# One RWKV layer of a two-layer model: receptance projection joined with its differences, key projection joined with key normalisation

## What was changed

Two pairs of stages become one stage each.

The first, `stage_receptance`, goes through the tokens in four pieces (256, 256, 256, 288). VectorE scales a piece, takes its differences and mixes it; TensorE multiplies it with all eight weight blocks, which now lie in SBUF together; ScalarE copies the sums out of a ring of four banks. The thirteen vectors come in eight transfers instead of thirteen, four on SyncE's queue and four, with the shift state, on ScalarE's. `x` is saved when the first piece is done, and the first block of the value weights is loaded into the first weight buffer when the last piece has used it. The last rows are turned behind the last product.

The second, `stage_key_projection`, goes by 24 units (8 column blocks x 3 chunks) through a ring of three banks. ScalarE copies each unit out and squares each finished block; between the products TensorE sums the heads of the block before, and from the sixth block on spreads the inverted norms. Norms are rooted and inverted in three groups (blocks 0 to 3, 4 to 6, 7). `bb` has two slots instead of eight, each free again when its store to DRAM is done.

```diff
+def stage_receptance(nc, K, I, x, h, xx, z, V, E, B, prev, O, w_r, spare_w, x_save, w_next):
+    bounds = [(g * GP, (g + 1) * GP if g < GROUPS - 1 else T) for g in range(GROUPS)]
...
         @block.sync
         def _(sp):
+            for a, b, v in src[0:4]:
+                sp.dma_start(rows[a:b, :], v).then_inc(loaded, 16)
+            for n in range(KD):
+                for dram, rs, ks in loads(n):
+                    sp.dma_start(w[n][rs, ks, :], dram).then_inc(w_loaded[n], 16)
...
+            sp.wait_ge(product, KD * (PIECES - 1) + 1)
+            sp.dma_start(w[0][:, :, :], w_next).then_inc(followed, 16)
+            sp.wait_ge(taken, 1)
             sp.dma_start(O.shift_p[0], last_row[0:1, :]).then_inc(stored, 16)
             sp.dma_start(O.shift_s[0], last_row[1:1 + NB, :]).then_inc(stored, 16)
...
         @block.tensor
         def _(pe):
+            pe.wait_ge(loaded, 16 * (len(src) + 1))
+            pe.transpose(tp, rows[:, :], K.ident[0:n_vec * KD, 0:n_vec * KD])
...
+            for p in range(PIECES):
+                a, b = bounds[p]
+                pe.wait_ge(mixed, p + 1)
+                for n in range(KD):
+                    u = p * KD + n
+                    if p == 0:
+                        pe.wait_ge(w_loaded[n], 16)
+                    if u >= RING:
+                        pe.wait_ge(evacuated, u - RING + 1)
+                    for k in range(KD):
+                        last = pe.matmul(acc[:, u % RING, 0:b - a], w[n][:, k, :], m[:, p % 2, k, 0:b - a], start=k == 0, stop=k == KD - 1)
+                    last.then_inc(product, 1)
             pe.wait_ge(picked, 2)
             for k in range(KD):
                 last = pe.transpose(tr[:, k, :], ends[:, k, :], K.ident[:, :])
             last.then_inc(turned, 1)
...
+        @block.scalar
+        def _(act):
+            act.dma_start(state[:, :], I.state_shift[0]).then_inc(loaded, 16)
+            for a, b, v in src[4:]:
+                act.dma_start(rows[a:b, :], v).then_inc(loaded, 16)
+            act.wait_ge(turned, 1)
+            act.activation(V[:, :, :].rearrange("p j k -> p (j k)"), tp, ACT.Copy)
...
+                    act.activation(z[:, n, a:b], acc[:, u % RING, 0:b - a], ACT.Copy).then_inc(evacuated, 1)
+                    if u == KD - 1:
+                        act.dma_start(x_save, x[:, :, :]).then_inc(kept, 16)
+            act.wait_ge(turned, 2)
+            act.activation(last_row[:, :], tr[:, :, :].rearrange("p k n -> p (k n)"), ACT.Copy).then_inc(taken, 1)
...
         @block.vector
         def _(dve):
+            for p in range(PIECES):
+                a, b = bounds[p]
+                for k in range(KD):
+                    at = p * GW
+                    last = dve.scalar_tensor_tensor(out=h[:, k, a:a + GP], in0=x[:, k, at:at + GP], scalar=K.gain[:, k:k + 1],
+                                                    in1=K.rstd[:, at:at + GP], op0=ALU.mult, op1=ALU.mult)
...
+                last = dve.tensor_tensor(xx[:, :, lo:a + GP], h[:, :, lo - 1:a + GP - 1], h[:, :, lo:a + GP], ALU.subtract)
+                if p == 0:
+                    dve.wait_ge(vectors_taken, 1)
...
+                if p >= 2:
+                    dve.wait_ge(product, KD * (p - 1))
+                for k in range(KD):
+                    last = dve.scalar_tensor_tensor(out=m[:, p % 2, k, 0:b - a], in0=xx[:, k, a:b], scalar=V[:, 0, k:k + 1], in1=h[:, k, a:b],
+                                                    op0=ALU.mult, op1=ALU.add)
+                last.then_inc(mixed, 1)
...
-def stage_keys(nc, K, V, E, B, k_, a_, kk, bb, kf, S):
+def stage_key_projection(nc, K, V, E, B, m, h, xx, z, x, w_k, first, spare_rows, S):
+    RING = 3
+    GROUP_OF = (0, 0, 0, 0, 1, 1, 1, 2)
+    GROUP_END = (4, 7, 8)
+    units = [(n, c) for n in range(KD) for c in range(NCH)]
...
         @block.sync
+            def store_kf(half):
+                ks = slice(half * 4, half * 4 + 4)
+                sp.wait_ge(kf_made, 4 * half + 4)
                 sp.dma_start(S.kf[:, ks, :], kf[:, ks, :]).then_inc(stored, 16)
+            def store_removed(k):
+                sp.wait_ge(kk_made, k + 1)
+                sp.dma_start(S.kk[:, k, :], kk[:, k, :]).then_inc(stored, 16)
+                sp.wait_ge(bb_made, 2 * k + 2)
+                sp.dma_start(S.bb[:, k, :], bb[:, k % 2, :]).then_inc(bb_stored[k % 2], 16)
...
+            store_kf(0)
+            for k in range(KD):
+                store_removed(k)
+                if k == 4:
+                    store_kf(1)
...
         @block.tensor
+            def sums(k):
+                pe.wait_ge(squared, k + 1)
+                if k in GROUP_END[:-1]:
+                    pe.wait_ge(rooted, GROUP_OF[k])
+                sums_of_heads(pe, E, total, k, kk[:, k, :]).then_inc(summed, 1)
+            def spread_norm(k):
+                pe.wait_ge(inverted, 2 * GROUP_OF[k] + 2)
+                if k >= 1:
+                    pe.wait_ge(kk_made, k)
+                spread_over_heads(pe, B, spread, k, norm[GROUP_OF[k]]).then_inc(spread_made, 1)
...
+            for u, (n, c) in enumerate(units):
+                if c == 0:
+                    pe.wait_ge(w_loaded[n % 2], 16 * (n // 2 + 1))
+                if u >= RING:
+                    pe.wait_ge(taken, u - RING + 1)
+                for k in range(KD):
+                    if n == 0:
+                        lead.mixed_part(pe, c, k)
+                    last = pe.matmul(acc[:, u % RING, 0:CW], w[n % 2][:, k, :], m[:, k, c * CW:(c + 1) * CW], start=k == 0, stop=k == KD - 1)
+                last.then_inc(product, 1)
+                if n >= 1 and c == 0:
+                    sums(n - 1)
+                if n in (5, 6) and c >= 1:
+                    spread_norm(2 * (n - 5) + c - 1)
+                if n == 6 and c == 0:
+                    turn(0)
+                if n == 7 and c == 1:
+                    spread_norm(4)
+            sums(KD - 1)
+            spread_norm(5)
+            spread_norm(6)
+            spread_norm(7)
+            for n in range(1, 6):
+                turn(n)
...
         @block.vector
+            def removed(k):
                 dve.wait_ge(kk_made, k + 1)
+                if k >= 2:
+                    dve.wait_ge(bb_stored[k % 2], 16 * (k // 2))
+                dve.tensor_tensor(bb[:, k % 2, :], kk[:, k, :], a_[:, k, :], ALU.mult).then_inc(bb_made, 1)
+                dve.tensor_tensor(bb_new[:, k, :], kk[:, k, SEQ:T], a_[:, k, SEQ:T], ALU.mult).then_inc(bb_made, 1)
...
+            lead.mix(dve)
             for k in range(KD):
+                halve(k)
+                if k < 4:
+                    key_features(k)
+            invert(0)
+            key_features(4)
+            for k in range(4):
+                normed(k)
+                removed(k)
+            key_features(5)
+            key_features(6)
+            invert(1)
+            normed(4)
+            key_features(7)
+            removed(4)
+            normed(5)
+            invert(2)
+            removed(5)
+            normed(6)
+            removed(6)
+            normed(7)
+            removed(7)
...
-            stage_linear(nc, K, "rr", m, KD, column_loads(I.rk_w_r[0], KD), KD, z, lead(0, (x, S.x, None)), w0, first(I.rk_w_v[0]))
...
-            stage_linear(nc, K, "rk", m, KD, column_loads(I.rk_w_k[0], KD), KD, xx, lead(2), w0)
-            stage_keys(nc, K, V, E, B, xx, z, h, m, x, S)
+            stage_key_projection(nc, K, V, E, B, m, h, xx, z, x, I.rk_w_k[0], w0, [wide[:, 0:512], wide[:, 512:1024], *narrow], S)
```

More of the change, by code:

```diff
@@ L2917, in stage_rwkv_vectors, with width @@
         ends = s.sb("ends", [P, KD, 1 + NB])
-        tp = s.ps("tp", [P, n_vec * KD])
-        tq = s.ps("tq", [P, KD, NB])
+        m = s.sb("m", [P, 2, KD, GP + NS])
+        w = spare_w + [s.sb(f"w{n}", [P, KD, P]) for n in range(KD - len(spare_w))]
+        acc = s.ps("acc", [P, RING, 512])
+        small = s.ps("small", [P, 512])
+        tp, tq = small[:, 0:n_vec * KD], small[:, 128:128 + KD * NB].rearrange("p (k n) -> p k n", k=KD)
+        te = small[:, 256:256 + KD * 16].rearrange("p (k n) -> p k n", k=KD)
         tr = s.ps("tr", [1 + NB, KD, P])
-        te = s.ps("te", [P, KD, 16])
-        made, spread, followed, scaled, shifted = (s.sem(n) for n in ("made", "spread", "followed", "scaled", "shifted"))
-        loaded, turned, taken, picked, stored = (s.sem(x) for x in ("loaded", "turned", "taken", "picked", "stored"))
+        made, spread, scaled, shifted, mixed = (s.sem(n) for n in ("made", "spread", "scaled", "shifted", "mixed"))
+        (loaded, turned, vectors_taken, taken, picked, stored, product, evacuated, kept, followed) = (s.sem(n) for n in (
+            "loaded", "turned", "vectors_taken", "taken", "picked", "stored", "product", "evacuated", "kept", "followed"))
+        w_loaded = [s.sem(f"w_loaded{n}") for n in range(KD)]
         block = s.block()
```

(166 more changed lines are left out.)

77 lines of the change are left out of this document (28 added, 49 removed).

## What the kernel has to compute

```python
def rwkv7_mixer(h, shift_prev, S0, mix, w_r, w_k, w_v, ...):
    x_prev = jnp.concatenate([shift_prev[:, None, :].astype(h.dtype), h[:, :-1]], axis=1)
    xx = x_prev - h
    xr, xw, xk, xv, xa, xg = (h + xx * mix[j] for j in range(6))
    r = xr @ w_r
    k = xk @ w_k
    v = xv @ w_v
    ...
    kk = hs((k * k_k).astype(jnp.float32))          # 16 heads of 64
    kk = kk / jnp.maximum(jnp.sqrt(jnp.sum(kk * kk, axis=-1, keepdims=True)), 1e-12)
    kf = k.astype(jnp.float32) * (1.0 + (a - 1.0) * k_a.astype(jnp.float32))
    ...
    seqs = (rf, hs(decay), kh, vf, -kk, kk * hs(a))     # into the recurrence
```

## Where the time went without the edit

| | |
|---|---|
| time, median of 3 | 4845.2 us (4844.2 to 4851.34) |
| the profiled execution: its time, its span | 4857.17 us, 4854.2 us |
| TensorE matmuls busy | 4251.5 us, 88% of the span |
| VectorE busy | 2865.4 us, 59% |
| ScalarE busy | 1110.0 us, 23% |
| mean granted clock of TensorE, in the profiled execution | 0.931 |
| stage of vectors and differences, in the trace | 2603.9 to 2634.2 us |
| receptance projection | 2634.2 to about 2752.3 us |
| key projection | 2970.1 to 3086.8 us |
| key normalisation | 3086.8 to 3135.2 us |

### One profiled run, no edit

One profiled execution on the slowest core, in us unless ns is written; L12 is line 12 of the kernel. 1 busy time (PEld: TensorE's weight loads), 2 busy tenths in 40 slices (PEclk: granted clock), 3 DMA queues, 4 the chain that ended last, 5 costly groups with the idle time before them and its releaser, 6 DMA issues. The chain is left out here.

```text
span 4854.2 us, 83027 instructions
## 1 busy us (share of the span) xinstructions
PE 4251.5 (88%) x33022; PEld 3212.7 (66%) x33022; DVE 2865.4 (59%) x4119; ACT 1110.0 (23%) x2115; POOL 316.6 (7%) x443
## 2 busy tenths in 40 slices
PE   8998889877767989999996999678887889999998
PEld 5565335444434778888995655377885578888897
DVE  3799665379941465655455122478995465555454
ACT  1200454344432212222000011122222122222100
POOL 0000000300035000000000000022220000000000
PEclk9999999899977999999998999799998889999999
DMA  3012000299976211112442231422213311111443
GB/s 103 22 36 61 8 1 1 58 320 355 367 227 170 69 52 40 43 43 60 127 128 84 71 113 66 156 63 55 64 38 157 83 50 43 43 43 35 111 138 113
DMA packets 557498, 463.32 MB, mean 95 GB/s; under 512 B 77409, under 2 KB 476297, under 8 KB 552986
## 3 DMA queue, kind: packets, MB, share of 16 engines
q1 hardware_dynamic: 526370, 409.36, 26.9%
q10 hardware_dynamic: 21088, 32.80, 2.0%
q0 software_dynamic: 9728, 16.80, 1.2%
HBM read 397.01 MB, written 61.71 MB: 94 GB/s over the span
## 5 line engine op out<-in xcount | busy, mean ns | idle before, releaser
L346 PE MATMUL proj_acc<-hT,oT 128*128 128x352 f32 x864 | 258.4, 462 | 6.2 <-SPq L320 6.2
L346 PEld LDWEIGHTS proj_acc<-hT,oT 128*128 128x128 f32 x864 | 165.5, 192 | 99.5 <-SPq L320 7.1
L550 DVE TENSOR_SCALAR_CACHE_REDUCE oT<-scores,proj_cand 128x384 bf16<-128x384 f32 (+1 forms) x186 | 164.4, 942 | 1.1
L2343 ACT ACTIVATE fup_c<-fup_c 128x1072 f32<-128x1072 f32 x44 | 48.3, 1097 | 503.2 <-DVEq L2391 503.2
L3362 POOL TENSOR_TENSOR scan_om<-scan_low,scan_level 128x512 f32<-128x512 f32 x80 | 131.5, 1655 | 391.9 <-PE scan_u L3444 294.2
L1261 DVE MAX8 sstick_best<-vtok 32x8 f32<-32x4100 f32 x32 | 141.1, 4409 | 0.0
L1264 DVE MATCH_REPLACE8 vtok<-sstick_best,vtok 32x4100 f32<-32x4100 f32 x32 | 140.8, 4401 | 0.0
L2547 PE MATMUL fdown_acc<-hidden,h 128*128 128x176 f32 x792 | 124.7, 316 | 9.3 <-SPq L2521 9.3
L2547 PE MATMUL fdown_acc<-hidden,oT 128*128 128x176 f32 x792 | 124.7, 316 | 9.1 <-SPq L2521 9.1
L1174 ACT ACTIVATE sstick_kT<-sstick_tp 128x512 f32<-128x512 f32 x248 | 127.7, 597 | 1.2 <-PE sstick_tp L1067 1.1
L2547 PEld LDWEIGHTS fdown_acc<-hidden,oT 128*128 128x128 f32 x792 | 121.4, 193 | 9.8 <-SPq L2521 9.5
(11 more groups left out here) (699 smaller groups left out, 9797.7 us busy)
## 6 DMA issues: line engine op xcount, KB each, us to landing
fup_w<-in_ffn_w_up SPq DMA_DIRECT2D x66, 512.0 KB, 4.9
oT<-in_ffn_w_down SPq DMA_DIRECT2D x48, 704.0 KB, 4.5
h<-in_ffn_w_down SPq DMA_DIRECT2D x48, 704.0 KB, 4.5
scores<-in_cache_sb_k SPq DMA_DIRECT2D x128, 256.0 KB, 5.5
qb<-in_cache_sb_k SPq DMA_DIRECT2D x128, 256.0 KB, 6.0
qi<-in_cache_sb_v SPq DMA_DIRECT2D x128, 256.0 KB, 5.7
ka<-in_cache_sb_v SPq DMA_DIRECT2D x128, 256.0 KB, 6.0
w_up_first<-in_ffn_w_up SPq DMA_DIRECT2D x22, 512.0 KB, 3.8
```

Of the source, the lines that this page charges most:

```text
L346: last = pe.matmul(acc[u][0:m, c, 0:CW], w[u][:, k, 0:m], hT[:, k, c * CW:(c + 1) * CW], start=(k == 0), stop=(k == KD - 1))
L550: self.mark(dve.tensor_scalar(self.junk[:, at:at + (CHOOSING[t] + 1) * P], score, at_least, 0.0, ALU.is_ge, ALU.add, accum_out=self.count[ ...
```

## Timing with the edit

Run time went down by 0.71%.

| | before | after |
|---|---|---|
| time, median of 4 | 4848.27 us (4844.2 to 4852.53) | 4815.73 us (4807.76 to 4818.27) |
| ratio, 95% interval | | 0.9929 (0.9917 to 0.9941) |
| span of the profiled execution | 4854.2 us | 4813.9 us |

By the ratio that is 34 us less than before (29 to 40); the medians differ by 32.5 us. Predicted were 23 us less, 4822 us in all.

A forecast was written before the change was run, and what follows sets the result against it. TensorE was taken to set the time around the change, with projections slid under two stretches where it isn't the limit. Receptance net 14 us and keys 9 us gained make 23 us, so 4822 us, range 4808 to 4836.

The forecast's parts named there:

- The start of the receptance: Receptance stage: first product waits for one quarter of the sequence, starting about 12 us in instead of 30; 18 us gained.
- More, shorter matmuls: Receptance products: cutting the sequence into pieces makes more, shorter matmuls, about 0.5 us lost.
- the first of them stay slow: Receptance products: the slow first products remain slow after the change; no size given.
- The end of the receptance: Receptance stage's end: transposition of the last rows, its copy and the small store come behind the last product; 4 us lost.
- The key stage: Key projection and normalisation: squares, key features, most sums and spreads move into the projection; 48.40 becomes 40, 9 us gained.
- the 15 us: Key projection: TensorE pays about 15 us for sums (0.78 each), spreads (1.55 each), a transposition and a short wait.
- the stretch behind the products: Key stage's end: last square and sum, three spreads, an inversion, a store slot and five transpositions remain, about 25 us.
- The way to the other side: Key stage: waiting sums and spreads drop the clock to 0.59, last three blocks' 43 us become 72, 4851 us; slower: chance 0.04.

## Looking back

### Why the prediction was right in its direction and range, and short by 10 us

**The main cause.** The kernel takes 32.5 us less by the medians, 34 by the ratio (29 to 40), where 23 were predicted. The change removes no work worth speaking of: TensorE's products are busy 4233.9 us in all, 4251.5 before. It puts work of VectorE and ScalarE that stood alone between two barriers under TensorE's products, which set the time there. By the traces, 30.2 us go between the first instruction of the vectors' stage and the recurrence's first load: 17.1 in vectors and receptance (148.3 to 131.3 us), 13.9 in the key stages (165.0 to 151.1), with 0.8 given back between. Built one at a time, the receptance join took 14.2 us from that stretch and the key join 15.7. The sum, 29.9, is the whole within 0.3 us, so neither needs the other. By the times the two alone gain 11 us (5 to 17) and 16 us (12 to 21), which fits 34 only within these intervals; that the gains add rests on the traces, one of each kernel. The Trainium skill has the advice behind it (Perfetto Trace Analysis, section Optimization Strategy): where the busiest engine changes over time, interleaving those regimes may help. The traces agree: two stretches with TensorE busy for 4.19 of 30.3 and 24.96 of 50.5 us shrank to 10.0 and 23.1.

**The start of the receptance: right, sized too small.** The prediction let the first product start 12 us into the stage, 8.7 for VectorE's share of a quarter and 3 for the vectors to be loaded and turned: 18 us gained. It starts at 10.0 us, 20.3 gained, because the 3 us ran beside VectorE and not behind it: the differences were ready at 2607.40 and the vectors at 2607.39. VectorE's own share was priced too low, which hid part of that: scaling, differences and mix took 9.7 us (4.14, 2.27 and 3.26), not 8.7. The two queues and joined loads only just make the vectors ready in time. With the thirteen vectors and the shift state sent one by one on one queue, VectorE waited 2.59 us and the first product came at 12.5 us. The Trainium skill says that issuing from several engines saves only the issue time, since all transfers share the same DMA engines (DMA: Bandwidth & Descriptors, section Issuing engines are not separate DMA queues). The traces agree as far as they go: issuing the small loads took 4.7 us on one queue and 1.7 us on two, with fewer of them, and the first product moved by 2.5 us, no more than the 3.0 saved in issuing.

**More, shorter matmuls: priced at 0.5 us, cost next to nothing.** The receptance's products kept TensorE busy for 115.9 us in chunks of 352 columns and for 116.0 in pieces of 256 and 288. That the first of them stay slow was right: the granted clock was 0.50 over the first 4.2 us of products before and over the first 3.9 after.

**The end of the receptance: right, with a consequence left out.** The last rows' transposition, copy and store behind the last product were put at 4 us lost. They cost 3.2: 5.3 us pass from the last product to the next stage, where 2.1 did. Not in the sum was what TensorE does next. Its granted clock over the value stage's first block was 0.88, and that block took 16.27 us for 14.39. With the last rows turned, copied and stored after the first product of the last piece, and nothing else changed, that block took 14.39 us again, and vectors and receptance took 128.3 us for 131.3. So about 5 us of the receptance's gain were given back by 3 us of small work and its echo.

**The key stage: mechanism right, three terms mis-sized.** Predicted were 48.4 us turned into 15 among the products and 25 behind them. First, the old normalisation was counted from its own first instruction; the last copy and the barrier ahead of it belong to what the join replaces, so 50.5 us lay behind the old last product: 2.1 us missed. Second, the 15 us were 13.4, of which 1.7 are a first block that ran slow (16.13 us for 14.44). The spread was priced at the 1.55 us that it took in the old stage at a clock of 0.59; among the products it takes 0.87 at 0.99, and with all spreads moved behind them the products ended 4.8 us earlier, where five spreads were priced at 7.8. Third, the stretch behind the products took 23.1 us, not 25; its last 11.7 us are the turning of five pieces of new rows, their last store and the barrier. Together 13.9 us gained where 8.4 were reckoned and 9 written.

**What carries the key gain.** With squares, sums and key features left among the products, but all spreads behind them, the key stage took 161.3 us, 3.7 under the old two stages and 10.2 over the whole change. (The old stages' first block took 14.44 us, both others' 16.13, so like for like the 3.7 are 5.4.) A spread among the products takes 0.87 us of TensorE's stream; behind them a round is 3.06 us of two engines taking turns. Some 3 us of the 10.2 are owed to the new stage's single PSUM bank set, where the old stage had two and a round took 2.39 us (an estimate, five rounds by 0.67); so the spreads carry about half of the 13.9.

**The way to the other side did not come.** The fear was that sums and spreads wait so often that the clock drops under the last products. TensorE was busy for 127.2 of the key stage's first 128.0 us, at a granted clock of 0.99.

**Over the whole time,** the terms add to 30.2 us and the medians moved by 32.5. The unchanged stretches of the profiled kernels scatter by 10 us ahead and 12 behind, so the 2 us between need no cause.

### What to carry to other kernels

Where a stage of VectorE work stands between two TensorE stages, cut it so that the first products wait only for the first piece, and put its small TensorE steps into the product stream, where they cost their full-clock time and the alternation with VectorE disappears. Price such a step at the clock of the stretch it moves to, and count the removed stage from the last product before it, barrier included. Look at what is left behind the last product: 3 us of transposition, copy and small store there cost 5, and moving them ahead of the last products brought that back.

### What the runs showed of the hardware that was not expected

Small work at a stage's end slowed the block that came after it. The value stage's first block took 16.2 to 16.5 us in the four kernels where the last rows were turned behind the products (TensorE had 1.0 us of transpositions, then 4.3 us of nothing), and 14.39 in the three where they were not. No run tells the transpositions from the idle time behind them as the cause. In the whole change the granted clock was 0.50 (1.2 GHz) over the first 3.5 us of that block, where one instruction over 352 columns took 0.59 us, and 1.00 (2.4 GHz) over its last 12.4, where one took 0.30. The Trainium skill (TensorE: Matmul & The Clock Gate, section What's actually happening) calls the slow clock the default that activity releases; the traces agree, with 0.88 granted over that block behind the idle time, and 1.00 where the last rows were turned earlier.

The key projection's first block shows a like pair of times, 16.13 us (0.89 granted over it with the whole change) or 14.44 us (1.00 before), but no part of the change goes with it: it was slow with the whole change, with the receptance join alone and with all spreads behind the products, and fast in the other four, one of which differs from the whole change only in its small loads. What decides it stays open; it is worth 1.7 us.

The same six instructions of a spread took 0.87 us at a granted clock of 1.00 and 1.55 us at 0.50, 2.4 us later behind the same products: the clock sets their time, and not their place.
